# Finer first units around a reordered load, and a query projection by three fp32r passes and a transpose

## The edit

The first x tiles 6 and 7 are now loaded after the second modulation block instead of before it. The first two feature blocks are cut into units of 4, 2 and 2 tiles; tile 6 is squared by ScalarE and scaled by GpSimd instead of VectorE. The query projection takes tokens as the stationary side, 256 query columns moving, in three fp32r passes (so the q blocks are split into halves like the others), is copied out by VectorE, and is transposed back in four pieces. The first conv tile comes ahead of the first score, two steps of the later modulation rows move from beside the value tiles to behind the query items, and the `D` slots move later.

```diff
-FIRST = [(k, hf) for k in range(DT) for hf in range(2)]
-X_AFTER = {0: (4, 5, 6, 7)}
+FIRST = [(0, 0, 4), (0, 4, 2), (1, 0, 4), (1, 4, 2), (0, 6, 2), (1, 6, 2)] + [(k, t, 4) for k in range(2, DT) for t in (0, 4)]
+X_AFTER = {0: (4, 5), 1: (6, 7)}
...
-STREAM += [("m25", _i, BLK, "mod") for _i in range(6, 11)] + [("wc1", 1, BLK, "pe")]
-STREAM += [("q", 0, BLK, "pe"), ("q", 1, BLK, "pe"), ("c", 0, BLK, "pe"), ("m25", 11, BLK, "mod"), ("c", 1, BLK, "pe")]
+STREAM += [("m25", _i, BLK, "mod") for _i in range(6, 10)] + [("wc1", 1, BLK, "pe")]
+STREAM += [("q", 0, BLK, "split"), ("q", 1, BLK, "split"), ("m25", 10, BLK, "mod")]
+STREAM += [("c", _i, BLK, "pe") for _i in range(3)] + [("m25", 11, BLK, "mod")]
...
         some("C")
+        if m == -NSB:
+            some("K")
...
-DSLOTS = (-7, -6, -4, -3, -1, 0, 2, 3, 5, 6)
+DSLOTS = (-3, -2, 1, 2, 4, 5, 6, 7, 8, 9)
-MODS_BESIDE = (9, 11, 13, 14, 15, 17, 19, 21, 22)
+MODS_BESIDE = (9, 11, 13, 14, 15, 17, 18, 19, 20)
...
# GpSimd
+                if t == 6:
+
+                    pool.wait_ge(x_rstd, 7)
+                    pool.wait_ge(xn_ok, 6)
+                    nc.gpsimd.tensor_scalar(xin[:, 6, :], xin[:, 6, :], rstd[:, 6:7], 1.0, ALU.mult, ALU.mult
+                                            ).then_inc(xn_ok, 1)
...
# VectorE, first units
-            nc.vector.tensor_tensor_reduce(junk, xin[:, 6, :], xin[:, 6, :], 1.0 / D, EPS, ALU.mult, ALU.add,
-                                           ss[:, 6:7]).then_inc(x6_sq, 1)
             x_scale(5)
+            mod_first(1)
+            h_lo_chunk(1)
+            a_lo_block(1)
...
-            x_scale(6)
+            h_lo_chunk(3)
             x_scale(7)
-            mod_first(1)
-            h_lo_chunk(0, 1)
-            a_lo_block(1)
+            mod_shift(2)
+            h_lo_chunk(4)
+            mod_gain(2)
+            h_lo_chunk(5)
+            a_lo_block(2)
...
# VectorE, queries
-            mods_to(MODS_GATE)
+            split_lo(AT["q", 0])
+            split_lo(AT["q", 1])
+            for i in range(2):
+                n = ITEM["qt", i]
+                dve.wait_ge(it_ps, n + 1)
+                nc.vector.tensor_copy(qt[:, 2 * i * P:2 * (i + 1) * P], ps[:, B_ITEM[n], 0:2 * P]).then_inc(it_free, 1)
             for j in range(CT):
                 item_lo(("q", j))
...
+            mods_to(MODS_GATE)
...
# TensorE, queries
-            for j in range(CT):
-                own_tile(item_start(("q", j))[:, 0:P], "q", j, P).then_inc(it_ps, 1)
+            for i in range(2):
+
+                n = AT["q", i]
+                bank = item_start(("qt", i))[:, 0:2 * P]
+                pe.wait_ge(w_hi, NTH[n] + 1)
+                qwhi, qwlo = (b(n).rearrange("p (k m) -> p k m", k=DT) for b in (hi_block, lo_block))
+                for k in range(DT):
+                    r = nc.tensor.matmul(bank, hhi[:, k, OWN0:], qwhi[:, k, :], start=k == 0, stop=False)
+                    if i and k == 0:
+
+                        r.then_inc(w_done, 1)
+                    nc.tensor.matmul(bank, hlo[:, k, OWN0:], qwhi[:, k, :], start=False, stop=False)
+                pe.wait_ge(w_lo, NTH[n] + 1)
+                for k in range(DT):
+                    r = nc.tensor.matmul(bank, hhi[:, k, OWN0:], qwlo[:, k, :], start=False, stop=k == DT - 1)
+                r.then_inc(it_ps, 1)
+
+            def q_transpose(j):
+                bank = item_start(("q", j))
+                if j == 3:
+                    pe.wait_ge(it_free, ITEM["qt", 1] + 1)
+                nc.tensor.transpose(bank[:, 0:P], qt[:, j * P:(j + 1) * P], ident[:]).then_inc(it_ps, 1)
+
+            q_transpose(0)
...
+            for j in range(1, CT):
+                q_transpose(j)
```

More of the change, by code:

```diff
@@ L52 @@
 A_COLS = 3 * P
-FIRST = [(k, hf) for k in range(DT) for hf in range(2)]
-POS = {kh: n for n, kh in enumerate(FIRST)}
-X_AFTER = {0: (4, 5, 6, 7)}
+FIRST = [(0, 0, 4), (0, 4, 2), (1, 0, 4), (1, 4, 2), (0, 6, 2), (1, 6, 2)] + [(k, t, 4) for k in range(2, DT) for t in (0, 4)]
+NFIRST = len(FIRST)
+OWN_POS = {k: n for n, (k, t, nt) in enumerate(FIRST) if t + nt == TT}
+X_AFTER = {0: (4, 5), 1: (6, 7)}
 KW_EL, V_EL = DT * P, DT * (2 * P + NG)
@@ L60 @@
 STREAM += [("m25", _i, BLK, "mod") for _i in range(6)] + [("wc1", 0, BLK, "pe")]
-STREAM += [("m25", _i, BLK, "mod") for _i in range(6, 11)] + [("wc1", 1, BLK, "pe")]
-STREAM += [("q", 0, BLK, "pe"), ("q", 1, BLK, "pe"), ("c", 0, BLK, "pe"), ("m25", 11, BLK, "mod"), ("c", 1, BLK, "pe")]
-for _i in range(2, 6):
-    STREAM += [("c", _i, BLK, "pe"), ("m25", 10 + _i, BLK, "mod")]
+STREAM += [("m25", _i, BLK, "mod") for _i in range(6, 10)] + [("wc1", 1, BLK, "pe")]
+STREAM += [("q", 0, BLK, "split"), ("q", 1, BLK, "split"), ("m25", 10, BLK, "mod")]
+STREAM += [("c", _i, BLK, "pe") for _i in range(3)] + [("m25", 11, BLK, "mod")]
+for _i in range(3, 6):
+    STREAM += [("c", _i, BLK, "pe"), ("m25", 9 + _i, BLK, "mod")]
+STREAM += [("m25", 15, BLK, "mod")]
 STREAM += [("wo", _i, BLK, "pe") for _i in range(4)]
@@ L130 @@
 EARLY = TT - WIN_T
-ITEMS = [("kw", 0), ("kw", 1), ("vt", 0), ("v", TT - 1), ("vs", 0)] + [("v", t) for t in range(EARLY, TT - 1)] + [("q", j) for j in range(CT)]
+ITEMS = [("kw", 0), ("kw", 1), ("vt", 0), ("v", TT - 1), ("vs", 0)] + [("v", t) for t in range(EARLY, TT - 1)] + [("qt", 0), ("qt", 1)] + [("q", j) for j in range(CT)]
 ITEM = {it: n for n, it in enumerate(ITEMS)}
 NITEMS = len(ITEMS)
-HI_NTH = {it: sum(m[0] != "vt" for m in ITEMS[:n + 1]) for n, it in enumerate(ITEMS)}
+HI_NTH = {it: sum(m[0] not in ("vt", "qt") for m in ITEMS[:n + 1]) for n, it in enumerate(ITEMS)}
 VECS = [("c", DT), ("b_sh", DT), ("b_sc", DT), ("b_sh2", DT), ("b_sc2", DT), ("g1", DT), ("g2", DT), ("gc", CT), ("ga", CT), ("cw0", CT),
@@ L232, in attention_order @@
             order.append(("V", *divmod(m - LAG, NPI)))
-        some("K")
+        if m > -NSB:
+            some("K")
     return order
@@ L355, in build @@
             z3[n] for n in "padm padc araw alow cin raw_cmp low_cmp".split())
+        qt = prob[:, 1, 1, 0:HALF]
         macc = {2: macc_kv, 3: macc_own}
@@ L368, in build @@
         B_T = (6, 7)
-        B_ITEM = [(6, 7)[(n - (n > ITEM["vs", 0])) % 2] for n in range(ITEM["q", 1])] + [4, 5, 6]
+        B_ITEM = [(6, 7)[(n - (n > ITEM["vs", 0])) % 2] for n in range(ITEM["q", 0])] + [3, 4, 5, 6]
         B_ITEM[ITEM["vs", 0]] = 0
@@ L490, in _ @@
                         sp.wait_ge(out_ps, STREAM[m][1] + 1)
-                    elif STREAM[m][0] == "q":
-                        sp.wait_ge(it_ps, ITEM["q", 2 * STREAM[m][1] + 1] + 1)
                     else:
@@ L495, in _ @@
                 elif RAW_AT[n] == R_HN:
-                    sp.wait_ge(h_lo, 2 * DT)
+                    sp.wait_ge(h_lo, NFIRST)
                     sp.wait_ge(hown_ok, DT)
@@ L515, in _ @@
                 if (kind, i) == ("m25", 15):
-                    sp.wait_ge(it_ps, ITEM["v", TT - 1] + 1)
+                    sp.wait_ge(it_ps, ITEM["qt", 1] + 1)
                     sp.dma_start(cm[:], dram["gains"][0:1, :].to_broadcast([P, D])).then_inc(gain_in[0], 16)
@@ L555, in x_root @@
                     pool.wait_ge(x6_sq, 1)
+                    x_mean(t)
+                    pool.wait_ge(x_ms, t + 1)
                 else:
@@ L591, in _ @@
             for k in range(DT):
-                p = POS[k, 1]
+                p = OWN_POS[k]
+                w = FIRST[p][2] * P
                 pool.wait_ge(hn_done, p + 1)
-                nc.gpsimd.tensor_copy(hown[:, k, :], hn[:, p % 4, HALF - NCV:HALF]).then_inc(hown_ok, 1)
+                nc.gpsimd.tensor_copy(hown[:, k, :], hn[:, p % 4, w - NCV:w]).then_inc(hown_ok, 1)
             pool.wait_ge(tables, 3)
@@ L605, in part_start @@
                 if part == 2:
-                    pool.wait_ge(xt_ps, 2 * DT)
+                    pool.wait_ge(xt_ps, NFIRST)
                 else:
@@ L683, in a_hi_block, with h_chunk @@
                 nc.scalar.activation(ahi1[:, k, :], araw[:, k, :], ACT.Copy).then_inc(ah_ok, 1)
-            def h_chunk(k, hf):
-                p = POS[k, hf]
-                cols = slice(hf * HALF, (hf + 1) * HALF)
+            def h_chunk(p):
+                k, t, nt = FIRST[p]
+                w, cols = nt * P, slice(t * P, (t + nt) * P)
                 act.wait_ge(mod_vec, k + 1)
@@ L692, in h_chunk @@
                     act.wait_ge(h_lo, p - 3)
-                    if FIRST[p - 4][1]:
+                    if p - 4 in OWN_POS.values():
                         act.wait_ge(hown_ok, FIRST[p - 4][0] + 1)
-                nc.scalar.activation(hn[:, p % 4, :], ps[:, B_T[p % 2], :], ACT.Identity, scale=a1[:, k:k + 1],
+                nc.scalar.activation(hn[:, p % 4, 0:w], ps[:, B_T[p % 2], 0:w], ACT.Identity, scale=a1[:, k:k + 1],
                                      bias=sh1[:, k:k + 1]).then_inc(hn_done, 1)
                 act.wait_ge(hn_done, p + 1)
-                nc.scalar.activation(hhi[:, k, cols], hn[:, p % 4, :], ACT.Copy).then_inc(h_hi, 1)
```

(122 more changed lines are left out.)

## What the kernel has to compute

```python
mod = silu(c) @ w_mod + b_mod                 # 6 parts of 1024
sh_m, sc_m, ga_m, sh_f, sc_f, ga_f = split(mod, 6)
h = rmsnorm(x, g_pre_mix) * (1.0 + sc_m) + sh_m
u = h @ w_in                                  # conv parts, q, six kv parts, gates
y_conv = rmsnorm(short_conv_mixer(u_conv, conv_w), g_conv_out)
y_attn = rmsnorm(nsa_mixer(q, k_cmp, v_cmp, k_sel, v_sel, k_win, v_win, gates, ...), g_attn_out)
x = x + ga_m * rmsnorm(concat(y_conv, y_attn) @ w_out, g_post_mix)
h = rmsnorm(x, g_pre_ffn) * (1.0 + sc_f) + sh_f
x = x + ga_f * rmsnorm((silu(h @ w_gate) * (h @ w_up)) @ w_down, g_post_ffn)
```

## Where the time went without the edit

| | |
|---|---|
| median of 3 runs | 302.56 us (301.75 to 316.49) |
| profiled execution, own time | 302.02 us |
| its span, slowest core | 300.2 us (cores 298.3 to 300.2) |
| TensorE matmul busy | 279.5 us (93%) |
| VectorE busy | 247.1 us (82%) |
| ScalarE busy | 184.4 us (61%) |
| chain that ended last | TensorE 66%, VectorE 13%, DMA 10% |

### One profiled run, no edit

The page is one execution under the profiler, slowest core; times in us unless marked ns, Lnnn a source line. Parts: engine busy times, 40 slices in busy tenths (PEclk is TensorE's granted clock), DMA queues, the critical chain, the costliest instruction groups (busy, mean ns, idle before and its releaser), DMA issues.

```text
span 300.2 us, 4346 instructions; the slowest of 8 cores (298.3 to 300.2 us)
## 1 busy us (share of the span) xinstructions
PE 279.5 (93%) x1561; PEld 228.7 (76%) x1561; DVE 247.1 (82%) x422; ACT 184.4 (61%) x295; POOL 65.8 (22%) x108
## 2 busy tenths in 40 slices
PE   4875999999999999899999899989999999999992
PEld 1243888889999999899789666448888888988781
DVE  3578998998999567998799977586998998986972
ACT  3553757537773465654778675456687787775830
POOL 8727211003010003866545320100000000000000
PEclk9998899999999999999999999999999999999998
DMA  6999999999999999999999300999999999993001
GB/s 165 314 306 356 304 337 338 334 338 346 338 348 318 324 336 341 348 343 350 338 331 337 131 0 7 329 327 336 337 336 355 330 347 343 347 337 124 0 0 70
DMA packets 14199, 84.40 MB, mean 281 GB/s; under 512 B 1633, under 2 KB 2913, under 8 KB 5218
## 3 DMA queue, kind: packets, MB, share of 16 engines
q1 hardware_dynamic: 14114, 84.13, 83.3%
q0 software_dynamic: 64, 0.01, 0.0%
HBM read 83.60 MB, written 0.52 MB: 280 GB/s over the span
## 4 chain that ended last, share of the span: by engine, by line
PE 66%; DVE 13%; DMA 10%; ACT 4%; POOL 2%; issue 2%; SPq 1%; DVEq 0%; ACTq 0%; POOLq 0%
PE ps L1663 7%; PE ps L1668 7%; PE ps L1664 7%; DMA raw_cmp<-in_m 5%; PE ps L1521 5%; DMA xin<-in_x_ctx 5%; DVE raw L927 4%; PE ps L1494 4%; PE ps L1377 3%; PE ps L1378 3%; PE ps L1382 3%; PE ps L1347 3%; PE ps L1349 3%; PE ps L1348 3%; PE ps L1558 3%
## 5 line engine op out<-in xcount | busy, mean ns | idle before, releaser
L921 DVE TENSOR_TENSOR low<-raw,whi 128x2048 fp32r<-128x2048 f32 (+2 forms) x17 | 37.0, 2174 | 6.9 <-ACT whi L669 6.8
L669 ACT ACTIVATE whi<-raw 128x2048 fp32r<-128x2048 f32 (+2 forms) x17 | 31.0, 1825 | 13.1 <-PE ps L1668 5.5
L1494 PE MATMUL ps<-hown,raw 128*128 128x130 f32 (+1 forms) x224 | 27.3, 276 | 0.0
L819 ACT ACTIVATE pth<-ps 128x512 fp32r<-128x512 f32 (+2 forms) x32 | 17.3, 540 | 15.5 <-PE ps L1558 15.3
L1494 PEld LDWEIGHTS ps<-hown,raw 128*128 128x128 f32 x224 | 26.2, 191 | 0.5
L656 POOL TENSOR_TENSOR rstd_own<-ms_own,half_neg 128x1 f32<-128x1 f32 x3 | 1.6, 545 | 105.9 <-DVE ms_own L1247 105.9
L1663 PE MATMUL ps<-whi,h2hi 128*128 128x512 f32 (+1 forms) x64 | 24.2, 383 | 0.0
L811 ACT ACTIVATE prob<-prob,smin 128x64 f32<-128x64 f32 (+2 forms) x24 | 18.4, 769 | 7.2 <-DVE smin L1176 7.2
L626 POOL TENSOR_SCALAR prob<-prob,wgt 128x64 f32<-128x64 f32 (+2 forms) x24 | 20.7, 872 | 9.0 <-DVE wgt L1190 9.0
L1196 DVE TENSOR_TENSOR ptl<-ps,pth 128x512 fp32r<-128x512 f32 (+2 forms) x32 | 19.7, 619 | 2.8 <-ACT pth L819 2.6
L1664 PE MATMUL ps<-low,h2hi 128*128 128x512 f32 x56 | 21.8, 390 | 0.0
(11 more groups left out here) (253 smaller groups left out, 790.0 us busy)
## 6 DMA issues: line engine op xcount, KB each, us to landing
raw<-in_m SPq DMA_DIRECT2D x22, 1024.0 KB, 21.5
raw<-in_gu SPq DMA_DIRECT2D x14, 1024.0 KB, 16.1
raw<-in_dn SPq DMA_DIRECT2D x7, 1024.0 KB, 15.1
raw_kv<-in_gu SPq DMA_DIRECT2D x6, 1024.0 KB, 13.4
raw<-in_c SPq DMA_DIRECT2D x5, 1024.0 KB, 19.6
xin<-in_x_ctx SPq DMA_DIRECT2D x8, 512.0 KB, 11.3
raw<-in_q SPq DMA_DIRECT2D x2, 1024.0 KB, 17.4
raw<-in_wo SPq DMA_DIRECT2D x2, 1024.0 KB, 27.2
```

The costliest lines, as they stand in the source:

```text
L669: nc.scalar.activation(hi_block(n), raw_block(n), ACT.Copy).then_inc(w_hi, 1)
L921: nc.vector.tensor_tensor(lo_block(n), raw_block(n), hi_block(n).bitcast(F32), ALU.subtract).then_inc(w_lo, 1)
L1494: r = nc.tensor.matmul(dst, w[:, j % 2, k, :], hown[:, k, NCV - width:NCV], start=(k == 0), stop=(k == DT - 1))
```

## Measured

Slower: a run takes 4.4% more time than it did.

The changed kernel is slower. The ratio to the kernel before is 1.0436 with a 95% interval of 1.0394 to 1.0477, that is about 13 us on 302; its profiled execution took 314.63 us and its slowest core spans 312.8 us instead of 300.2.

What follows compares the result with a forecast made beforehand. The prediction took TensorE to bound the kernel where the change acts. It summed 302.56 - 1.5 (start) - 1.0 (query projection) + 2.0 (delayed first reduction) to about 302.1 us, and predicted 302.0 us, range 298.3 to 305.2.

Steps and rivals of the forecast that it cites:

- The start: TensorE fills gaps between about 23 and 30 us with pieces of the second unit; third feature block earlier: minus 1.5 us.
- the rest to follow: At the start: after the third feature block begins about 1.5 us earlier, what comes after it also moves earlier.
- the forecast's own slower case: Start gains nothing because VectorE paces it, and the first score reduction's delay is paid in full, 4 us: 305.6 us.
- The query projection: Query stage: some 7.3 us becomes 48 matmuls, 5.8 us, plus four transposes, 0.5 us: minus 1.0 us.
- The delayed first reduction: First score reduction, behind VectorE's low halves and two modulation steps, comes some 4 us later; conv work covers some: plus 2 us.
- The worst case of the forecast: Strongest way to the slower side: first reduction's delay paid in full, 4 us, and no gain at the start: 305.6 us.

## Review

### Why the prediction was wrong

**The main cause.** The changed kernel is slower because it puts TensorE into three waits in front of other engines, of 3.5, 3.9 and 2.2 us, and after each one TensorE ran for some microseconds at 1.2 instead of 2.4 GHz. With all three cut, to at most 1.1, 1.3 and 0.6 us, by reordering alone, the clock fell to half behind none of them and the feed-forward part began at 201.6 us instead of 212.1; before the change it began at 200.5.

**The start, forecast as 1.5 us gained, lost 2.7 on the slowest core.** The forecast reasoned about VectorE's load and about how much work TensorE could get between 23 and 30 us. It did not read TensorE's list in order: the transposes of tiles 6 and 7 stand ahead of a unit on tiles 0 to 3 that could start at 27.7 us, and TensorE is in order. These tiles came late (a 1 MB block is loaded ahead of them, and GpSimd's 1.56 us of scaling stands before the last root), so TensorE waited until 30.9 us and then ran at a granted clock of 0.50. With the transposes behind the ready units alone, the first units ended at 66.8 us instead of 69.7, against 66.3 before (medians of eight cores). The step "the rest to follow" fails even then: the third feature block started 1.8 us earlier than before the change, about as forecast, but TensorE then stood 1.3 us in front of VectorE's low half, behind two modulation reductions of 1.28 us, and by the end of the first units nothing of the gain was left; the first query matmul began at 100.3 us against 100.8. That VectorE paces the start was the forecast's own slower case.

**The query projection, forecast as 1.0 us less, gave some 0.4.** Its matmuls took 5.8 us (103.8 to 109.6) as forecast and its transposes 0.6, against 7.3, so 0.9 less. The stage up to the first score came out only 0.4 us shorter once the conv tile that now precedes the score is taken out, with a gap of 0.25 us in front of that score. The direction held, and the projection's own time was not the cause.

**The delayed first reduction: right mechanism, size off.** The forecast said that four low halves in a row and two modulation steps delay the first score reduction by 4 us and that TensorE would wait before the third score, and put 2 us on it. The reduction came at 119.13 instead of 111.56 us, of which 2.7 were inherited from the start, so 4.9 of its own. The wait was 3.92 us, not 2, because the conv tiles are in order in the same list and those behind the third score could not fill it. What the sum lacked is what stands behind a wait: the next conv tile took 3.72 us instead of 1.95. The stretch added 6.5 us. Moving only the two modulation steps, of 2.6 us together, took 3.9 to 5.1 us off the stretch from the first score to the first transpose of probabilities. Filling the wait with matmuls that nobody reads left the third score where it was but kept the clock at 1.00, and the stretch behind it took 10.8 us instead of 12.0 to 13.2.

**The half clock could have been foreseen.** The kernel before shows it in its own windows, on five of its eight cores; on the slowest the granted clock is 0.57 and 0.58 from 28 to 32 us, behind its short waits there (the longest 1.2 us):

```profile
28.00:30.00 2.00, 1.64 (x6) 0.57 1.02 352
30.00:32.00 2.00, 2.00 (x7) 0.58 1.02 310
```

The Trainium skill states on its page "TensorE: Matmul & The Clock Gate", in the section "What's actually happening", that an idle TensorE is let through only half of its clock pulses, 1.2 instead of 2.4 GHz. The trace of the changed kernel agrees, with 0.50 from 120 to 124 us right behind a wait of 3.92 us. The worst case of the forecast, 305.6 us, priced its one wait by length only and left the other two out, and so its range ended far too low.

**The late modulation steps were not weighed at all.** The sum had no term for them. The change moves them from slots up to 6 to slots up to 9. Conv tiles end at slot 6, so in slots 7 to 9 TensorE has little work beside VectorE's 1.28 us steps. VectorE comes late to the row sums, whose PSUM bank the first attention output needs. VectorE's timeline of the changed kernel, the last modulation step and then the reading of the row sums:

```profile
158.83 1.37 DVE L997 SCALAR_TENSOR_TENSOR macc_own<-raw,siluc,macc_own 128x1024 f32<-128x1024 f32 x1
...
161.08 0.68 DVE L1180 TENSOR_TENSOR cm<-ps,cm 128x512 f32<-128x512 f32 x1
```

TensorE waited 2.25 us for it, and the clock fell again, another 1.6 us. With only these steps moved to earlier slots, none behind the last conv tile, the wait was 0.63 us and the feed-forward part began 3.9 us earlier.

### What to carry to other kernels

Price a new wait of a busy TensorE by its length and by the work behind it at half clock; here half clock added 1.1 to 2.3 us to the wait of 3.9 us, by core, and 1.6 us to that of 2.25. When work is cut finer to fill a gap, read the in-order list of the engine that is to fill it: one entry that waits for late data holds all that is ready behind it. Side work of another engine belongs beside TensorE work that covers it, not ahead of the result that TensorE needs next.

### What the runs showed of the hardware that was not expected

Matmuls that nobody reads made the kernel faster: four of 0.9 us in the wait before the third score kept the granted clock at 1.00 on all eight cores, and the stretch behind took 10.8 instead of 12.0 to 13.2 us.

A wait of 2.2 us near 160 us, before the first transposes of the attention output, was followed by a granted clock of 0.50 on all eight cores of the changed kernel. With the same wait it was so on only four of eight cores when the two modulation steps had been moved behind the first score reductions, and on three of eight when TensorE was kept busy in the wait 40 us earlier. So the same wait costs more on one core than on another, and what decides it stayed open.
